# Ten narrow groups of turned operands, and the next pair's decay and rate behind level 4 of the inverse

### What is the reference?

```python
decay = jnp.exp(-jnp.exp(w_log))            # w_log from w0 + tanh(xw @ w1) @ w2
a = jax.nn.sigmoid(a0 + (xa @ a1) @ a2)     # the rate
kk = kk / jnp.maximum(jnp.linalg.norm(kk, axis=-1, keepdims=True), 1e-12)
k = k * (1.0 + (a - 1.0) * k_a)
def frame_step(S, inp):
    r_t, w_t, k_t, v_t, kk_t, a_t = inp
    sa = jnp.einsum('bhvk,bhk->bhv', S, -kk_t)
    S = (S * w_t[:, :, None, :] + sa[..., None] * (kk_t * a_t)[:, :, None, :]
         + v_t[..., None] * k_t[:, :, None, :])
    o_t = jnp.einsum('bhvk,bhk->bhv', S, r_t)
    return S, o_t
...
bonus = jnp.sum(rh * kh * r_k, axis=-1, keepdims=True) * vh
```

### What was edited?

The products `kv` and `ab`, whose groups write two 64x64 results side by side, become `vt`, `kt`, `at` and `bt`, whose groups write one. Only `vt` stays ahead of level 2; `kt`, `at`, `bt` and the product `w` are put one group between `z` and `t` and one between `t` and the next `z` of levels 2, 4, 8 and 16. The decay and the rate of the next pair go from behind the bonus to behind level 4, and ScalarE's tanh of them and VectorE's work on them go later as well. On VectorE the output of the pair before is scaled and gated ahead of the receptance, not behind the keys, and the bonus is moved out between the first and the second group of the first X. On TensorE the spread of the output's root goes ahead of the second half of the receptance.

```diff
@@ lists
-        WIDE = ("lr", "kr", "ab", "kv", "tt", "mp")
+        WIDE = ("lr", "kr", "tt", "mp")
...
+        PRODUCTS = (groups(["lr", "kr", "vt", "z2"]) + ["kt.0", "t2.0", "t2.1", "kt.1", "z4.0", "z4.1"]
+                    + ["at.0", "t4.0", "t4.1", "at.1", "z8.0", "z8.1"] + ["bt.0", "t8.0", "t8.1", "bt.1", "z16.0", "z16.1"]
+                    + ["w.0", "t16.0", "t16.1", "w.1", "z32.0", "z32.1"] + groups(["x32", "tt", "mp", "n"]))
@@ ScalarE, half
+                move("vt", M_VT)
+                move("z2", M_Z)
+                move("kt", M_KT, [0])
+                move("kt", M_KT, [1])
+                move("z4", M_Z)
+                move("at", M_AT)
                 if not last:
                     decay_tanh(n + 1)
-                move("kv", (M_KT, M_VT))
-                move("z2", M_Z)
-                move("ab", (M_AT, M_BT), [0])
+                move("z8", M_Z)
                 if not last:
                     rate_tanh(n + 1)
-                move("z4", M_Z)
-                move("ab", (M_AT, M_BT), [1])
-                move("z8", M_Z)
-                move("w", M_W, [0])
+                move("bt", M_BT)
                 move("z16", M_Z)
-                move("w", M_W, [1])
+                move("w", M_W)
+                move("z32", M_Z)
                 split(Idx(0, p0 + 4 * n + 6))
-                move("z32", M_Z)
@@ VectorE, pair
+                if c:
+                    output_scaled(c - 1)
+                    output_gated(c - 1)
                 mix(c, 0, 3, 3, sq[:, 0, :], zr)
...
-                if c:
-                    output_scaled(c - 1)
-                    output_gated(c - 1)
@@ VectorE, half
-                for g in range(2):
-                    first_x(g)
-                turned(1)
+                first_x(0)
                 st.wait(pair_pe, n, "bonus")
                 b = (g0 + 5) % 2
                 V.scalar_tensor_tensor(sq[:, 1, :], psum[:, b, :], 64.0, zv, ALU.mult, ALU.mult).then_inc(bank_free[b], 1)
+                first_x(1)
+                turned(1)
                 masked("kr", M_AK, M_RK)
...
-                beside = {8: decay_exponent, 16: decay_sums, 32: rates} if n < NC - 1 else {}
+                beside = {16: decay_exponent, 32: decay_sums} if n < NC - 1 else {}
...
+                if n < NC - 1:
+                    rates(n + 1)
@@ TensorE, pair
                     key_spread(c)
+                    output_spread(c - 1)
                     receptance(range(4, NC - 2))
                     gate(c - 1)
-                    receptance(range(NC - 2, NC - 1))
-                    output_spread(c - 1)
-                    receptance(range(NC - 1, NC)).then_inc(panel_done, 1)
+                    receptance(range(NC - 2, NC)).then_inc(panel_done, 1)
@@ TensorE, half
                 bonus(n)
-                if n < NC - 1:
-                    decay_and_rate(n + 1)
...
+                product("vt", [(None, None)])
...
-                product("kv", [(M_KD, None)], [(None, None)], needs=[by_pool("kd")])
-                level(2, lambda: a_and_b(0))
-                level(4, lambda: a_and_b(1))
-                level(8, lambda: w_of(0))
-                level(16, lambda: w_of(1))
-                level(32)
+                level(2, lambda g: product("kt", [(M_KD, None)], needs=[by_pool("kd")], gs=[g]))
+                level(4, lambda g: product("at", [(M_A, None)], gs=[g]))
+                if n < NC - 1:
+                    decay_and_rate(n + 1)
+                level(8, lambda g: product("bt", [(M_BD, None)], needs=[by_pool("bd")], gs=[g]))
+                level(16, lambda g: product("w", [(M_AK, M_VT)], needs=[by_dve("kr"), by_act("vt")], gs=[g]))
+                product("z32", [(M_OFF, M_T)], needs=[by_pool("off32"), by_dve("t16")])
+                product("x32", [(M_Z, M_X)], needs=[by_act("z32"), by_dve("x16")])
```

More of the change, by code:

```diff
@@ L393, in groups @@
             return [f"{n}.{g}" for n in names for g in range(2)]
-        PRODUCTS = (groups(["lr", "kr", "kv", "z2"]) + ["ab.0"] + groups(["t2", "z4"]) + ["ab.1"] + groups(["t4", "z8"]) + ["w.0"]
-                    + groups(["t8", "z16"]) + ["w.1"] + groups(["t16", "z32", "x32", "tt", "mp", "n"]))
+        PRODUCTS = (groups(["lr", "kr", "vt", "z2"]) + ["kt.0", "t2.0", "t2.1", "kt.1", "z4.0", "z4.1"]
+                    + ["at.0", "t4.0", "t4.1", "at.1", "z8.0", "z8.1"] + ["bt.0", "t8.0", "t8.1", "bt.1", "z16.0", "z16.1"]
+                    + ["w.0", "t16.0", "t16.1", "w.1", "z32.0", "z32.1"] + groups(["x32", "tt", "mp", "n"]))
         EVENTS = {
@@ L402, in build @@
             post_dve: ["oinverse", "out"],
-            half_act: (groups(["kv", "z2"]) + ["ab.0"] + groups(["z4"]) + ["ab.1"] + groups(["z8"]) + ["w.0"] + groups(["z16"])
-                       + ["w.1"] + groups(["z32", "tt", "n"]) + ["o"]),
+            half_act: groups(["vt", "z2", "kt", "z4", "at", "z8", "bt", "z16", "w", "z32", "tt", "n"]) + ["o"],
             half_dve: ["a", "b", "r", "k"] + groups(["lr", "x1", "t1", "kr"])
@@ L2532, in half, with level @@
                 pe.wait_ge(bank_free[v_bank], n * 3 + (g0 + 4) // 2 + 1)
-                def level(b, beside=lambda: None):
+                product("vt", [(None, None)])
+                def level(b, beside):
                     product(f"z{b}", [(M_OFF, M_T)], needs=[by_pool(f"off{b}"), by_dve(f"t{b // 2}")])
-                    beside()
-                    out = (M_X, M_Z) if b != LEVELS[-1] else (M_Z, M_X)
-                    product(f"{'tx'[b == LEVELS[-1]]}{b}", [out], needs=[by_act(f"z{b}"), by_dve(f"x{b // 2}")])
@@ L2551, in half @@
-                level(32)
+                    beside(0)
+                    product(f"t{b}", [(M_X, M_Z)], needs=[by_act(f"z{b}"), by_dve(f"x{b // 2}")])
+                    beside(1)
+                level(2, lambda g: product("kt", [(M_KD, None)], needs=[by_pool("kd")], gs=[g]))
[3 more added lines that the diff above has]
+                level(8, lambda g: product("bt", [(M_BD, None)], needs=[by_pool("bd")], gs=[g]))
@@ L2552, in half @@
+                level(16, lambda g: product("w", [(M_AK, M_VT)], needs=[by_dve("kr"), by_act("vt")], gs=[g]))
+                product("z32", [(M_OFF, M_T)], needs=[by_pool("off32"), by_dve("t16")])
+                product("x32", [(M_Z, M_X)], needs=[by_act("z32"), by_dve("x16")])
                 if n < NC - 1:
                     dense_part(n + 1, tile_bank(n + 1, 2), 0, range(NC)).then_inc(panel_done, 1)
-                product("tt", [(M_X, (M_AT, M_W))], needs=[by_dve("x32"), by_act("ab"), by_act("w")])
@@ L2555, in half @@
-                product("mp", [(M_TA, (M_BT, M_RB))], needs=[by_act("tt"), by_dve("lr")])
-                product("n", [(M_BT, M_TW), (M_KT, M_VT)], needs=[by_act("tt"), by_act("kv")])
+                product("tt", [(M_X, (M_AT, M_W))], needs=[by_dve("x32"), by_act("at"), by_act("w")])
+                product("mp", [(M_TA, (M_BT, M_RB))], needs=[by_act("tt"), by_act("bt"), by_dve("lr")])
+                product("n", [(M_BT, M_TW), (M_KT, M_VT)], needs=[by_act("tt"), by_act("kt")])
                 for ch in range(8):
```

### What does the profiler show before the change?

The page is one execution under the profiler, slowest core; times in us unless marked ns, Lnnn a source line. Parts: engine busy times, 40 slices in busy tenths (PEclk is TensorE's granted clock), DMA queues, the critical chain, the costliest instruction groups (busy, mean ns, idle before and its releaser), DMA issues.

```text
span 2531.9 us, 43925 instructions
## 1 busy us (share of the span) xinstructions
PE 2457.0 (97%) x16868; PEld 2022.6 (80%) x16868; DVE 1283.7 (51%) x2052; ACT 949.1 (37%) x1525; POOL 1112.9 (44%) x623
## 2 busy tenths in 40 slices
PE   8999999999999999999999999999999999999997
PEld 6767888888787787888887788888888878888886
DVE  3666755336314367453367655565668873322113
ACT  4553422223534434222245333333355553332221
POOL 4434544444433345444434333332357744444442
PEclk9999999999999999999999999999999999999999
DMA  6312232332232122333323111111123223232331
GB/s 180 100 30 75 84 100 92 99 100 75 93 116 82 52 84 84 94 97 96 96 75 97 43 36 51 43 35 35 36 78 99 92 91 100 92 100 91 100 99 50
DMA packets 57998, 207.23 MB, mean 82 GB/s; under 512 B 6464, under 2 KB 9192, under 8 KB 57592
## 3 DMA queue, kind: packets, MB, share of 16 engines
q1 hardware_dynamic: 54288, 196.37, 24.9%
q10 hardware_dynamic: 3240, 7.67, 1.2%
q0 software_dynamic: 320, 1.05, 0.1%
HBM read 201.36 MB, written 3.70 MB: 81 GB/s over the span
## 4 chain that ended last, share of the span: by engine, by line
PE 88%; DVE 7%; ACT 2%; issue 2%; DMA 0%; POOL 0%; SPq 0%; DVEq 0%; ACTq 0%; POOLq 0%
PE banks L2024 24%; PE banks L2026 24%; PE banks L2025 24%; PE banks L2514 6%; PE banks L2268 1%; PE banks L2285 1%; PE banks L2571 1%; PE banks L2249 1%; PE banks L2244 1%; PE banks L2190 1%; PE banks L2420 1%; PE banks L2253 1%; DVE sb_m L1679 0%; DVE sb_m L1693 0%; DVE sb_m L1698 0%
## 5 line engine op out<-in xcount | busy, mean ns | idle before, releaser
L1880 POOL TENSOR_TENSOR sb_wl<-sb_raw,sb_wh 128x1024 fp32r<-128x1024 f32 (+1 forms) x366 | 886.1, 2424 | 1011.5 <-ACT sb_wh L485 1011.0
L2024 PE MATMUL banks<-sb_bh,sb_wh 128*128 128x512 f32 x2656 | 1048.4, 395 | 23.0 <-DVE sb_bl L1449 10.1
L2026 PE MATMUL banks<-sb_bh,sb_wl 128*128 128x512 f32 x2656 | 1037.0, 390 | 0.0
L2025 PE MATMUL banks<-sb_bl,sb_wh 128*128 128x512 f32 x2656 | 1035.4, 390 | 0.0
L2024 PEld LDWEIGHTS banks<-sb_bh,sb_wh 128*128 128x128 f32 x2656 | 499.7, 188 | 141.7 <-issue 28.6
L2026 PEld LDWEIGHTS banks<-sb_bh,sb_wl 128*128 128x128 f32 x2656 | 499.5, 188 | 106.3
L2025 PEld LDWEIGHTS banks<-sb_bl,sb_wh 128*128 128x128 f32 x2656 | 499.9, 188 | 104.6 <-issue 2.2
L485 ACT CAST sb_wh<-sb_raw 128x1024 fp32r<-128x1024 f32 (+1 forms) x366 | 376.5, 1031 | 489.0 <-PE banks L2026 483.6
L1112 DVE SCALAR_TENSOR_TENSOR sb_x<-sb_x,banks 128x512 f32 x72 | 49.5, 688 | 312.4 <-PE banks L2026 312.4
L2514 PE MATMUL banks<-sb_m 64*64 64x64 f32 (+1 forms) x4352 | 173.7, 233 | 3.6 <-DVE sb_m L1690 0.9
L2514 PEld LDWEIGHTS banks<-sb_m 64*64 64x64 f32 x4352 | 163.0, 136 | 15.0 <-issue 6.8
(11 more groups left out here) (347 smaller groups left out, 2650.3 us busy)
## 6 DMA issues: line engine op xcount, KB each, us to landing
sb_raw<-w SPq DMA_DIRECT2D x366, 512.0 KB, 3.5
sb_decay<-decay_rows ACTq DMA_DIRECT2D x2, 2048.0 KB, 10.5
sb_x<-xT SPq DMA_DIRECT2D x4, 512.0 KB, 7.0
out<-sb_x SPq DMA_DIRECT2D x4, 512.0 KB, 2.6
bias_rows<-sb_brow ACTq DMA_DIRECT2D x1, 1536.0 KB
sb_pj<-pT POOLq DMA_DIRECT2D x2, 512.0 KB, 4.1
sb_t<-bias_rows ACTq DMA_DIRECT2D x1, 512.0 KB, 3.6
sb_sq<-bias_rows ACTq DMA_DIRECT2D x1, 512.0 KB, 4.7
```

Of the source, the lines that this page charges most:

```text
L1880: nc.gpsimd.tensor_tensor(wl[:, s, 0:cols], raw[:, s, 0:cols], wh[:, s, 0:cols].bitcast(F32), ALU.subtract).then_inc(lo_ready, 1)
L2024: nc.tensor.matmul(out, hi_a, hi_b, start=first, stop=False)
L2025: nc.tensor.matmul(out, hi_a, lo_b, start=False, stop=False)
L2026: return nc.tensor.matmul(out, lo_a, hi_b, start=False, stop=last)
```

### How fast was the old version?

| | us |
| --- | --- |
| median of three runs | 2534.71 |
| profiled execution, its own time | 2533.66 |
| its span | 2531.9 |
| TensorE matmuls busy in the span | 2457.0 (97%) |
| VectorE / ScalarE / GpSimd busy | 1283.7 / 949.1 / 1112.9 |
| of the chain that ended last, TensorE | 88% |
| matmuls of `product`, L2514, from 1416 to 1845 us | 173.7 |

### What was expected?

TensorE bounds the kernel, nearly gapless but for a 2.27 us wait in seven of eight pairs. Per pair 7.0 + 0.95 + 1.5 + 0.4 = 9.85 us against 10.76 or 12.97, some 13 us saved: 2521 us, 2509 to 2531.

### What happened to the run time?

The kernel now needs 1.1% less time.

The changed kernel takes 2508.09 us (median of four runs, 2506.19 to 2513.04) against 2535.47 us for the kernel before (median of four); the ratio is 0.9894, with a 95% interval of 0.9877 to 0.9911.

What follows compares the result with a forecast made beforehand.

Steps and rivals of the forecast that it cites:

- the work moved into the levels of the inverse: In the levels of a pair: 0.95 us of turned operands, 1.5 of decay and rate, 0.4 for ScalarE's tanh and table load.
- the clock: Behind the bonus wait: five of seven pairs at low clock, about half kept away; 3.1 us saved there instead of 0.9.
- The main cause: Between bonus and rate product: TensorE's 2.27 us wait for VectorE to empty the bonus bank goes, in seven of eight pairs.
- The start of level 2: Ahead of the levels: the transposes end, letting level 2 start, near 7.0 us behind a pair's first product.
- A new wait for the first transpose: Ahead of level 2: TensorE still idles for about 1.3 us until VectorE has the first transpose.
- the contrary case: Inside the inverse: new idle time drops the clock every pair, table load fully stalls level 8; 2540 us, slower 0.04.
- The stall behind the tanh: In level 8: copies stand behind ScalarE's 1.28 us table load and 0.69 us tanh; 0.4 us put down.

### Why the prediction had the cause and missed the size

The forecast was 2521 us, with a range of 2509 to 2531; the kernel takes 2508.09, so the gain is 27.4 us where about 13 had been put down (the forecast's terms, 0.9 us for each of seven pairs and 2.2 more for half of five at low clock, add up to 12). The direction and the cause were right. The step that failed is the price of two terms: the work moved into the levels of the inverse, put down at 2.85 us a pair and measured at 1.40, and the clock, put down at 5.5 us in all and measured at 10.7.

**The main cause, forecast rightly.** In seven of the eight pairs TensorE stood idle for 2.3 to 2.7 us because VectorE had to empty the bonus bank before the next pair's rate could start, and in six of them it ran at low clock for a while behind that. The change takes this wait out and leaves one of 0.85 us ahead of level 2 (2.19 in the first pair), and the clock no longer falls. It does so by two routes at once, each enough alone for nearly the whole gain: with only decay and rate moved behind level 4 the kernel took 2507.91 us, and with only VectorE's new order and the earlier spread 2509.83, against 2508.09 with everything.

**Where the 27.3 us of the seven pairs come from.** The clock gives 10.7. At full clock the stretch from a pair's first product to its dense panel goes from 24.53 to 21.86 us, 2.67 less, or 18.7 for seven pairs; 2.1 are lost again, most of them in the first pair. Of the 2.67 us, about 1.4 are the wait, 0.85 are decay and rate running side by side, and 0.4 are idle time inside the levels.

**The clock, too small.** The forecast took five of seven pairs to be low, at 2.2 us each, and about half of that to be saved. It was six of seven, and the first product to the dense panel took 26.06 us on average against 24.53 in the one pair that kept its clock: 7 x 1.53 = 10.7 us. All of it came back; the granted clock of the stretch went from 0.97 to 1.00. That idle time was the cause is shown by a kernel that kept the rate's late start and filled the wait with nine extra matmuls: 11 us faster, at a clock of 1.00. The Trainium skill, in "TensorE: Matmul & The Clock Gate", section "HAM oscillation — how this bites in real kernels", says that an engine which waits between bursts is throttled again and starts the next burst cold, in an example whose waits, for DMA, are longer than these. This trace agrees in six of its seven waits, with a granted clock of 0.50 over 3.5 us behind a wait of 2.27 us, and not in the seventh, where the clock stayed at 1.00 behind 2.29 us.

**The moved work, the largest miss.** The forecast put the moved work on top of the levels at full price: 0.95 us of turned operands, 1.5 of decay and rate and 0.4 for ScalarE's tanh, 2.85 us a pair. They grew by 15.17 - 13.77 = 1.40. The other 1.45 us, 10 us over seven pairs, has two sources.

The first is that decay and rate took 0.90 us and not 1.5. One reads partitions 0 to 63 and the other 64 to 127, and behind level 4 their matmuls start in pairs. Behind the bonus they could not, since the rate had to wait for its bank there: with the rest of the change kept and these two put back, they took 1.75 us one after the other. That is 0.6 of the 1.45 us, and the forecast had no such term. That the different halves are what lets them start together was not tried by itself.

The second, some 0.8 us, is idle time: the forecast added 0.4 us of it, and in fact it fell by 0.4, since the levels already had holes for the turned operands. They looked full, since matmul rows overlap and TensorE read as busy for 12.39 of 12.70 us in one of them. But 32 records (rows of the trace, 32 for the two groups of one product) take 0.93 us where nothing is waited for, so the 416 records of the levels are worth 416 / 32 x 0.93 = 12.1 us, and they took 13.77, so 1.7 us were idle. With the change 448 records and the 0.90 us of decay and rate are worth 13.9 of 15.17 us, and 1.3 are idle. The row that tells is that of the weight loads: idle for about 0.2 us at each step from one level to the next, until VectorE's addition, which is about half of what the count gives. The turned operands fall into these holes: with VectorE's order alone the levels took 13.77 us, and with the narrow groups added, which bring 0.93 us of work into the levels, they took 13.59. Decay and rate with their tanh do not: put behind level 4 on top of that, they make 13.59 into 15.17 us, their own 0.90 and 0.68 of new idle time. With all groups between `z` and `t` the holes came back at three steps, and the levels took 15.51 us in place of 15.17; so the even split pays, but only 0.34 us a pair.

The Trainium skill, in "Perfetto Trace Analysis", section "Identifying the Most-Contended Engine", warns that the busy share of matmuls does not tell how close TensorE is to its peak, and names the busy share of the weight loads among the better measures. This case agrees: in the 12.70 us where matmuls read as busy for 12.39 the weight loads did for 11.73, and the holes of 0.18 to 0.25 us stood in the weight loads' rows and not in the matmuls'.

**The start of level 2, about right.** Forecast at 7.0 us behind the first product, measured at 6.69. A new wait for the first transpose was expected at 1.3 us and came at 0.85; it did not lower the clock, as the contrary case had feared.

**The stall behind the tanh, about right.** 0.4 us was put down. TensorE's matmuls wait 0.28 us and its weight loads 0.42 us in level 8 for copies that stand behind the 1.28 us table load.

**What had been taken for granted.** That decay and rate must leave the place behind the bonus. With the rest of the change kept and these two put back, TensorE had no wait there but in the first pair, and the kernel took 2502.46 us, 5.6 us less than the change: behind the bonus they fill the 0.85 us before level 2, and level 8 has no tanh to wait for. The two remedies for one wait do not add.

### What carries over to other kernels?

Before work is priced at its new place, look for holes there in the weight loads, and compare the stretch's records with the rate of a stretch that waits for nothing; work that falls into holes is nearly free: 0.93 us of turned operands made the levels 0.18 us shorter. See also whether two products that use different halves of the partitions can start together at the new place: here they took 0.90 us there and 1.75 one after the other. When a wait ends on a bank, see whether its eviction can come earlier before the product that waits is moved: here either did it, and with the narrow groups in place both together took 5.6 us more than the earlier eviction without the move. A short idle time of TensorE is worth its length and the clock that may fall behind it, and both are read from the windows behind the wait.

### What did the runs show of the hardware that had not been expected?

The length of an idle time does not settle by itself whether the clock falls. Before the change six of seven waits of 2.3 to 2.7 us were followed by the low level, and one of 2.29 us was not. With the change the first pair waits 2.19 us before level 2 and the granted clock is 1.00 all the way. In the first pair of the kernel with decay and rate put back, a stretch of 8 us that begins with a wait of 1.24 us has a mean of 0.79, and so has the one with VectorE's order alone, with a wait of 1.23 us. What decides it was not tried.
